# Expert weights in transfers of 2 MB instead of 1 MB, on the same ring

### What does this kernel compute?

```python
def expert_block(args):
    xb, e = args
    g = xb @ w_gate[e] + b_gate[e]          # (rows, 1024) @ (1024, 1024)
    u = xb @ w_up[e] + b_up[e]
    g = jnp.minimum(g, SWIGLU_LIMIT)
    u = jnp.clip(u, -SWIGLU_LIMIT, SWIGLU_LIMIT)
    glu = g * jax.nn.sigmoid(SWIGLU_ALPHA * g)
    return ((u + 1.0) * glu) @ w_down[e] + b_down[e]
```

### Which lines change?

The six slots become one tensor, of which a slot is a slice. The experts' weights use it as three double slots: six transfers of 2 MB per expert (four rows per partition, runs of 16 KB), each with one of three semaphores. TensorE waits once per pair of chunks; a double slot is loaded again when both of its chunks are done. The dense stage's chunks stay as they were.

```diff
+PAIR_F = 2 * SLOT_F
+PAIRS = 3
...
-        raw = [keep(f"raw{s}", [P, SLOT_F]) for s in range(SLOTS)]
+        ring = keep("raw", [P, SLOTS * SLOT_F])
+        raw = [ring[:, s * SLOT_F:(s + 1) * SLOT_F] for s in range(SLOTS)]
+        pair_buf = [ring[:, j * PAIR_F:(j + 1) * PAIR_F] for j in range(PAIRS)]
...
-            rows = w[0].rearrange("e (p c k) n -> e c p k n", k=KC, p=P)
+            rows = w[0].rearrange("e (p j k) n -> e j p k n", k=2 * KC, p=P)
...
-                sp.wait_ge(*used(DENSE_CH - SLOTS + n))
-                sp.dma_start(raw[n][:, :].rearrange("p (k n) -> p k n", k=KC), expert_src(kind, e, c))\
-                    .then_inc(raw_loaded[n], 16)
+                for slot in (2 * n, 2 * n + 1):
+                    sp.wait_ge(*used(DENSE_CH - SLOTS + slot))
+                sp.dma_start(as_rows(pair_buf[n]), expert_pair(kind, e, j)).then_inc(pair_loaded[n], 16)
...
-                def load(i, c):
-                    n = pos(i, c)
-                    s = ring(i, c, SLOTS)
-                    kind = "gud"[c // MCH]
-                    sp.wait_ge(mm_done, n - (SLOTS - 1))
-                    sp.dma_start(raw[s][:, :].rearrange("p (k n) -> p k n", k=KC),
-                                 expert_src(kind, i - (kind == "d"), c % MCH)).then_inc(raw_loaded[s], 16)
+                def load(i, j):
+                    at_ = pair_at(i, j)
+                    kind = "gud"[2 * j // MCH]
+
+                    sp.wait_ge(mm_done, pos(i, 2 * j) - 2 * PAIRS + 2)
+                    sp.dma_start(as_rows(pair_buf[at_]), expert_pair(kind, i - (kind == "d"), j % (MCH // 2)))\
+                        .then_inc(pair_loaded[at_], 16)
...
-                    pe.wait_ge(raw_loaded[ring(i, c, SLOTS)], loaded_value(i, c))
-                    w = raw[ring(i, c, SLOTS)][:, :].rearrange("p (k n) -> p k n", k=KC)
+                    j, half = divmod(c, 2)
+                    if half == 0:
+                        pe.wait_ge(pair_loaded[pair_at(i, j)], loaded_value(i, j))
+                    w = as_rows(pair_buf[pair_at(i, j)])[:, half * KC:(half + 1) * KC, :]
```

More of the change, by code:

```diff
@@ L112, in hybrid_step @@
         raw_loaded = [sem(f"raw_loaded{s}") for s in range(SLOTS)]
+        pair_loaded = [sem(f"pair_loaded{j}") for j in range(PAIRS)]
         part = ExitStack()
@@ L265, in chunk_view, with expert_pair, as_rows @@
             return raw[n % SLOTS][:, :].rearrange("p (k n) -> p k n", k=KT if order[n][0] == "in" else KC)
-        def expert_src(kind, e, c):
+        def expert_pair(kind, e, j):
             w = {"g": w_gate, "u": w_up, "d": w_down}[kind]
-            rows = w[0].rearrange("e (p c k) n -> e c p k n", k=KC, p=P)
-            return rows[e, c] if isinstance(e, int) else rows[bass.ds(e, 1), c].rearrange("a p k n -> (a p) k n")
+            rows = w[0].rearrange("e (p j k) n -> e j p k n", k=2 * KC, p=P)
+            return rows[e, j] if isinstance(e, int) else rows[bass.ds(e, 1), j].rearrange("a p k n -> (a p) k n")
+        def as_rows(buf):
+            return buf.rearrange("p (k n) -> p k n", n=D)
         def expert_src_plain(kind, e, c):
@@ L277, in expert_src_plain @@
             return rows[bass.ds(e, 1), c].rearrange("a p k n -> (a p) k n")
-        FIRST_STREAM = [("g", 0, c) for c in range(MCH)] + [("u", 0, c) for c in range(MCH)]
+        FIRST_STREAM = [("g", 0, 0), ("g", 0, 1), ("u", 0, 0), ("u", 0, 1), ("g", 1, 0), ("g", 1, 1)][0:PAIRS]
         POOL_STEPS = 24 + 2 * Q
@@ L300, in first @@
             def first(n):
-                kind, e, c = FIRST_STREAM[n]
-                sp.wait_ge(*used(DENSE_CH - SLOTS + n))
-                sp.dma_start(raw[n][:, :].rearrange("p (k n) -> p k n", k=KC), expert_src(kind, e, c))\
-                    .then_inc(raw_loaded[n], 16)
-            for n in range(SLOTS - OUT_CH):
-                first(n)
+                kind, e, j = FIRST_STREAM[n]
+                for slot in (2 * n, 2 * n + 1):
+                    sp.wait_ge(*used(DENSE_CH - SLOTS + slot))
+                sp.dma_start(as_rows(pair_buf[n]), expert_pair(kind, e, j)).then_inc(pair_loaded[n], 16)
+            first(0)
             for t in range(TT):
@@ L312, in _ @@
                     .then_inc(h2_stored[t % 2], 16)
-            for n in range(SLOTS - OUT_CH, SLOTS):
+            for n in range(1, PAIRS):
                 first(n)
@@ L973, in pos, with pair_pos, pair_at, loaded_value @@
             return i * NCH + (c - MCH)
[L975 to L981, removed]
+        NPAIR = NCH // 2
+        def pair_pos(i, j):
+            return pos(i, 2 * j) // 2
+        def pair_at(i, j):
+            return pair_pos(i if isinstance(i, int) else 1, j) % PAIRS
+        assert NPAIR % PAIRS == 0
+        def loaded_value(i, j):
             if isinstance(i, int):
-                return 16 * ((DENSE_CH + pos(i, c)) // SLOTS + 1)
-            base = (DENSE_CH + pos(1, c)) // SLOTS + 1
-            return (i - 1) * (16 * NCH // SLOTS) + 16 * base
+                return 16 * (pair_pos(i, j) // PAIRS + 1)
+            return (i - 1) * (16 * NPAIR // PAIRS) + 16 * (pair_pos(1, j) // PAIRS + 1)
         with ExitStack() as experts:
@@ L1073, in _ @@
             def _(sp):
-                def load(i, c):
-                    n = pos(i, c)
-                    s = ring(i, c, SLOTS)
-                    kind = "gud"[c // MCH]
-                    sp.wait_ge(mm_done, n - (SLOTS - 1))
-                    sp.dma_start(raw[s][:, :].rearrange("p (k n) -> p k n", k=KC),
-                                 expert_src(kind, i - (kind == "d"), c % MCH)).then_inc(raw_loaded[s], 16)
-                for c in range(SLOTS, 2 * MCH):
-                    load(0, c)
+                def load(i, j):
[4 more added lines that the diff above has]
+                        .then_inc(pair_loaded[at_], 16)
+                for j in range(PAIRS, MCH):
+                    load(0, j)
                 with sp.Fori(1, E) as i:
[L1085 to L1088, removed]
+                    for j in range(NPAIR):
+                        load(i, j)
+                for j in range(MCH, NPAIR):
+                    load(E, j)
             @block2.gpsimd
@@ L1414, in _ @@
                 down(E)
-        LOADS = (DENSE_CH + TOTAL) // SLOTS
+        LOADS = DENSE_CH // SLOTS
         with ExitStack() as extra:
```

### What does the profiler show before the change?

How to read it: one execution, slowest core, us unless ns; L and a number is a source line. 1 busy time by engine, 2 the same in 40 slices (tenths; PEclk the granted TensorE clock), 3 DMA queues, 4 the chain that set the end, 5 groups by cost and what they waited for, 6 DMA issues and landing times. The chain is left out here.

```text
span 1458.5 us, 44319 instructions
## 1 busy us (share of the span) xinstructions
PE 1311.3 (90%) x19905; PEld 1021.7 (70%) x19905; DVE 464.3 (32%) x705; ACT 137.7 (9%) x276; POOL 287.5 (20%) x305
## 2 busy tenths in 40 slices
PE   4999989757999999999999999999999999999710
PEld 2777744323878888887878878779878788779500
DVE  1310153351322333323233333232332433223234
ACT  3200111200000000000001000000010000001103
POOL 3000000142121122112211211122122111211226
PEclk9999999967999999999999999999999999999955
DMA  9735620045899999999999999999999999999562
GB/s 325 217 131 212 248 85 26 21 168 194 349 404 407 402 409 403 413 411 400 410 408 403 402 396 403 406 407 418 406 405 409 401 412 406 408 415 406 206 256 72
DMA packets 87449, 476.94 MB, mean 327 GB/s; under 512 B 14468, under 2 KB 24172, under 8 KB 37718
## 3 DMA queue, kind: packets, MB, share of 16 engines
q1 hardware_dynamic: 73842, 456.59, 78.8%
q0 software_dynamic: 10496, 18.27, 3.4%
q10 hardware_dynamic: 3075, 1.58, 0.5%
HBM read 466.45 MB, written 17.44 MB: 332 GB/s over the span
## 5 line engine op out<-in xcount | busy, mean ns | idle before, releaser
L1381 PE MATMUL acc<-raw,ht 128*32 128x256 f32 x12288 | 726.5, 382 | 28.5 <-DVE ht L1215 11.6
L1381 PEld LDWEIGHTS acc<-raw,ht 128*32 128x32 f32 x12288 | 571.4, 111 | 175.1 <-issue 73.9
L1381 PE MATMUL acc<-raw,at 128*32 128x256 f32 x6144 | 346.2, 379 | 3.2 <-DVE y_sb L1230 2.8
L1381 PEld LDWEIGHTS acc<-raw,at 128*32 128x32 f32 x6144 | 281.7, 110 | 54.7 <-issue 4.8
L1116 POOL DMA_INDIRECT expert_rows<-y_sb,y_idx x96 | 117.7, 1226 | 369.8 <-ACT y_idx L1154 322.3
L1105 POOL DMA_INDIRECT rows<-h_rows,row_next x90 | 91.5, 1017 | 466.5 <-DVE row_next L1210 447.1
L1262 DVE TENSOR_TENSOR g_sb<-acc,bias_gu 128x768 f32<-128x768 f32 x32 | 30.6, 957 | 331.8 <-PE acc L1381 331.8
L1151 ACT ACTIVATE y_sb<-y_sb,table 128x256 f32<-128x256 f32 x96 | 41.8, 498 | 934.3 <-DVE y_sb L1230 934.3
L849 PE MATMUL acc<-h_t,raw 128*128 128x288 f32 (+1 forms) x512 | 118.3, 393 | 1.1 <-DVE h_t L611 1.1
L849 PEld LDWEIGHTS acc<-h_t,raw 128*128 128x128 f32 x512 | 96.8, 190 | 22.1 <-issue 2.2
L1221 DVE STREAM_TRANSPOSE at<-a_sb 128x768 f32<-128x768 f32 x32 | 51.3, 1603 | 148.7 <-PE acc L1381 148.7
(11 more groups left out here) (219 smaller groups left out, 504.9 us busy)
## 6 DMA issues: line engine op xcount, KB each, us to landing
raw<-in_w_gate SPq DMA_DIRECT2D x128, 1024.0 KB, 7.3
raw<-in_w_up SPq DMA_DIRECT2D x128, 1024.0 KB, 6.0
raw<-in_w_down SPq DMA_DIRECT2D x128, 1024.0 KB, 6.9
raw<-in_w_ada SPq DMA_DIRECT2D x24, 1024.0 KB, 13.0
raw<-in_w_in SPq DMA_DIRECT2D x8, 1024.0 KB, 14.3
picked<-expert_rows SPq DMA_DIRECT2D x4, 2048.0 KB, 9.2
raw<-in_w_out SPq DMA_DIRECT2D x4, 1024.0 KB, 4.8
x_sb<-in_x_prompt SPq DMA_DIRECT2D x1, 2048.0 KB, 9.0
```

The lines of the kernel that those rows point to most:

```text
L1381: mm = pe.matmul(out_[b][q * TB:(q + 1) * TB, :], x[:, b, k, :], w[:, kk, q * CW:(q + 1) * CW], start=(k == 0), stop=(k == KT - 1))
```

### What were the times without the change?

| | |
|---|---|
| time, median of 3 runs | 1454.46 us (1452.66 to 1457.34) |
| the profiled execution's own time | 1460.34 us |
| its span in the profile | 1458.5 us |
| PE busy (matmul) | 1311.3 us (90%) |
| PEld busy (weight load) | 1021.7 us (70%) |
| DVE / POOL / ACT busy | 464.3 / 287.5 / 137.7 us |
| matmuls of the experts (L1381) | 726.5 us with `ht`, 346.2 us with `at` |
| expert weights, issue to landing, median | gate 7.3, up 6.0, down 6.9 us |
| bytes moved by DMA | 476.94 MB, mean 327 GB/s |

### Faster or slower?

New time over old: 1.0106, so slower.

| | before | after |
|---|---|---|
| time, median of 4 runs each | 1455.47 us (1452.66 to 1457.34) | 1471.06 us (1467.81 to 1471.9) |
| ratio to before, 95% interval | | 1.0106 [1.0088, 1.0123] |
| span of the profiled execution | 1458.5 us | 1469.5 us |
| DMA packets of the SyncE queue (q1) | 73842 | 46194 |
| TensorE idle for an expert weight transfer, page's part 5 | not listed | first releaser of the down product |

The change costs 15.6 us, 1.06%.

A forecast was written before the change was run, and what follows sets the result against it. TensorE was taken to bound the kernel where the change acts; 8 us of late transfers less 3 us of saved semaphore waits made about 5 us more, 1459.5 us, range 1444 to 1484.

The forecast's parts named there:

- TensorE bounds the expert stage before, with 4.7 us to spare for every transfer: Expert weight ring before: transfers land 5.4 to 8.1 us after issue, needed after 12.8 us; 4.7 us spare at worst.
- The bytes stay, so the products stay as long, and the gaps on TensorE do not follow slot boundaries: Expert products on TensorE: no fewer bytes move, so 30.7 us per expert stay; gaps do not sit at every slot boundary.
- Landing of a 2 MB transfer: 9.5 us, at worst 10.7 us: Expert weight transfers: 2.6 us more than 1 MB, so 6.9 + 2.6 = 9.5 us to land, at worst 10.7 us.
- The transfer is needed 10.24 us after its issue, so the median still fits: Double slots: needed 4 x 2.56 = 10.24 us after issue; median landing fits, worst case misses by 0.5 us.
- One miss of 0.5 us in every second expert, 8 us: TensorE waits for late weight transfers in the expert stage: 16 x 0.5 = 8 us lost.
- Six semaphore waits fewer per expert: 3 us gained at most: Semaphore waits removed in each expert: at most 0.1 us per expert, 3 us in all.
- The end is safe: Last 36 us of the kernel: DMA share only 0.63, so the last weights arrive early.
- The way to the other side: runs of 16 KB are cheaper for the DMA engines: Expert transfers: landing under 9 us, 1.54 us gaps shrink by a third, 16 us, 1438 us; faster by over 0.3%: chance 0.26.

The follow-up runs named there:

- only the late issue: Kernel before, 1 MB transfers kept, two issued together once both halves of a double slot are eaten, TensorE waiting per chunk: 1449.87 us, ratio 0.9957.
- only the wait for whole pairs: Kernel before, 1 MB transfers each issued when its own slot is eaten, TensorE waiting for both chunks before the first: 1454.3 us, ratio 0.9991.

### Why was the prediction right, and where it was wrong?

The main cause first. After the change, a 2 MB transfer is issued when both chunks of its double slot are eaten and must have landed whole when TensorE is done with two further pairs. In front of the second half of the down product that leaves 9.70 us, and the transfer lands 10.3 us after its issue (median). In 25 of the 29 experts between 400 and 1340 us TensorE's weight loads waited for a down transfer, 17.2 us in all, and 19.5 us for any transfer. With three more double slots, and the same transfers of 2 MB, the kernel took 1452.65 us and had no such wait: 1471.06 - 1452.65 = 18.4 us is the price of the short ring (the kernel before, run beside each, took 1455.47 and 1455.2 us). In the traces of these two kernels an expert took 32.54 and 31.93 us (from the start of VectorE's gate bias in the third expert to that in the last: (1355.46 - 411.69) / 29 and (1337.74 - 411.79) / 29), so 943.77 - 925.95 = 17.8 us of it lie in the expert stage.

How the 17.8 us divide is open. The short ring's trace has 19.5 us of waits for transfers that the deep ring's has not, and also 8.1 us more of TensorE gaps that no transfer ended (booked as issue, 41.4 against 33.3 us). Together that is more than was lost: after a wait the loads catch up in part (96 loads took 4.91 us after one, 5.13 us before it). If all of the 8.1 us counted in full, 9.7 us would be left for the waits. Whether the short ring makes these gaps longer too, or only that execution had more of them, no run shows.

Point by point:

- *TensorE bounds the expert stage before, with 4.7 us to spare for every transfer.* This held, with less to spare: by the semaphore records that are complete, the least was 3.5 us. Before, no wait for an expert transfer is listed, and each of the two new rules alone left the time as it was or better: with only the late issue 1449.87 us, with only the wait for whole pairs 1454.3 us, against 1455.2 us for the kernel before, run beside them.
- *The bytes stay, so the products stay as long, and the gaps on TensorE do not follow slot boundaries.* The products stayed as long. The gaps booked as issue were 43.0 us before and 41.4 us after in the two traces, but the execution traced before was nearly 5 us slower than its median, so that the gaps stayed is not shown.
- *Landing of a 2 MB transfer: 9.5 us, at worst 10.7 us.* This step failed for the transfer that decides. The profile's figures, 9.4 us median and 10.4 us at most (600 to 1000 us), look like a hit, but hold only first gate and second up transfers. The second down transfer landed after 10.3 us (median), 12.0 us at worst. The sum started from 6.9 us, a median over streams; from the 7.3 us that the page before gives for gate, the same sum, an estimate, comes to 9.9 us.
- *The transfer is needed 10.24 us after its issue, so the median still fits.* This step failed, too. The 10.24 us are four chunks of weight loads; measured, the second down transfer had 9.70 us. The count left out the time from the last weight load of the freed pair to the issue of the transfer, in which the last matmuls end (one takes 379 ns by its record) and SyncE starts. At 10.3 us the median of this transfer would have missed even 10.24 us. Gate transfers land as late (10.0 us median) and hardly wait, since TensorE's stop in down gives them longer: 824.84 - 814.85 = 9.99 us from issue to use in one expert, 0.48 us of it the stop.
- *One miss of 0.5 us in every second expert, 8 us.* This is the term that was mis-sized, by the two steps above: 25 of 29 experts waited for down, 17.2 / 25 = 0.69 us each, so 0.67 us per expert with the rest. The size of a miss was near; that every second expert would miss rested on no row. In the whole execution the page books 17.6 us of weight-load waits for down, and the kernel became 15.6 us slower.
- *Six semaphore waits fewer per expert: 3 us gained at most.* Not tested alone. The version with six double slots has six waits fewer, too, and took 0.2% less than before (ratio 0.998 [0.9966, 0.9993]); its ring differs as well.
- *The end is safe.* This held for the last product, which waited 3.29 us after and 3.27 us before, both booked as issue, and for no transfer. The down product before it waited 0.44 us for its second transfer, like those ahead of it.
- *The way to the other side: runs of 16 KB are cheaper for the DMA engines.* Not enough to matter. With the old transfers of 1 MB, issued in pairs and waited for in pairs, the kernel took 1476.13 us, 5 us more than with transfers of 2 MB, but the intervals of the two ratios to before overlap ([1.0118, 1.0169] and [1.0088, 1.0123]), so a gain by the larger run is not shown. The gaps were not a third shorter after the change. The rate was not raised: 409 and 414 GB/s in two stretches with 2 MB and six double slots, 408 and 413 GB/s with transfers of 1 MB issued two at a time. The Trainium skill, DMA: Bandwidth & Descriptors, section "Rules for kernel authors", asks for 1 MiB or more per DMA for maximum bandwidth; the traces agree, in that 1 MB was already enough here.

The direction and the range were right, and so was the mechanism, a pair that lands too late. The forecast of about 5 us more was a third of the 15.6 us that came: the window was half a microsecond shorter than counted, and the transfer that decided landed 0.8 us later. The direction was partly luck, as the step as written had the median transfer land in time.

### What carries over to other kernels?

When transfers are merged in a ring of unchanged size, count the window anew: from the semaphore that frees the whole slot to the first use of the whole transfer, with the time from the last use to the issue taken off, and compare it with the landing of the slowest stream, not with a median over streams. See first which transfers a landing figure covers: here it left out the one that was late. To issue 1 MB transfers two at a time, and to wait for two of them at once, were each free here, and cost 1.4% together; keeping one of the two by single transfers, or adding slots where memory is free, avoided the loss. Longer transfers did not raise the rate here: it was 405 to 413 GB/s with 1 MB and 409 to 414 GB/s with 2 MB where TensorE did not wait for them.

### What did the runs show of the hardware?

- A run of 16 KB goes as one packet: the SyncE queue has 73842 - 46194 = 27648 packets less. 384 MB in runs of 8 KB are 49152 packets, in runs of 16 KB 24576, so 24576 of the difference is data. The other 3072 are 192 transfers fewer at 16 packets each; the count of packets under 512 B fell by 14468 - 11395 = 3073. The Trainium skill, DMA: Bandwidth & Descriptors, section "Why a DMA increments its semaphore by 16 and not by 1", says that each of up to 16 engines writes one increment; the packet counts agree.
- Landing time under load does not tell how much is to spare. With six double slots a transfer had ten chunks, 10 x 2.56 = 25.6 us, and still landed 9.5 to 10.7 us after its issue (600 to 1000 us, where a landing is given), close to the 7.8 to 10.4 us of the short ring.
- Issuing the 1 MB transfers two at a time, later than before, made the kernel 0.43% faster [0.29%, 0.56%]. Its TensorE gaps booked as issue came to 33.8 us in 75 gaps between 400 and 1340 us, those of the six double slots to 33.3 us in 70, against 43.0 us in 87 before. The trace of before is of an execution nearly 5 us slower than its median, so part of this difference belongs to that execution and not to the kernel: the gaps differ by 9.2 us, the medians by 5.3 us. Why the order of issue would matter to the gaps stays open. In every trace most of them come 6 or 7 us after the first gate load of an expert, with which a turn of TensorE's loop begins. The Trainium skill, Runtime: NRT & Kernel Launch, section "Instruction fetch mechanics", tells of a stall when a taken branch leaves the prefetched window; no run here tests that these gaps are such a stall.
